# Column scales by ScalarE and VectorE's SBUF products at other places of a recurrence step

## The diff under test

GpSimd: the fetch of three weight pieces moves behind the keys and backward queries of its step, and the column for A's scan goes one scaled state sooner. ScalarE writes the kept boundary column itself, by an exponential of one column of the scan's result, ahead of `EP`; its waits for VectorE's column products before it rewrites `EN` go. VectorE no longer reads `EN` in `scale_columns` and no longer copies its column; A's column products move from behind the first state of a step to ahead of the next step's scan of A, and `mixed` moves from behind the gate product to ahead of the scan of B.

```diff
@@ GpSimd, step
                 queries_backward(l, i - 3)
+                if i == 8:
+                    fetch(("h", l, 3))
+                elif i == 12:
+                    fetch(("qk", l))
+                elif i == 16:
+                    fetch(("nv", l))
                 scaled_forward(l, i, 1)
+                middle(l, "A", i + 2, BA)
                 scaled_forward(l, i, 2)
-                middle(l, "A", i + 2, BA)
...
-                    elif i == 8:
-                        fetch(("h", l, 3))
-                    elif i == 12:
-                        fetch(("qk", l))
-                    elif i == 16:
-                        fetch(("nv", l))
@@ ScalarE, bound_ln and scale_down
                     act.wait_ge(h_pool, (l, "kin" + d, n - 1))
-                    act.wait_ge(h_dve, (l, "g" + d, n - 1))
@@ ScalarE, scale_up
+                edge = 0 if d == "A" else 128
+                fn(sm((26 if d == "A" else 28) + n % 2), C[n % 2][:, edge:edge + 1], AF.Exp)
                 fn(EP[n % 2].rearrange("p (t c) -> p t c", t=4), t4(C[n % 2], 1 if d == "A" else 0, 128), AF.Exp,
                    scale=-1.0).then_inc(*h_act.by((l, "ep" + d, n)))
@@ VectorE, scale_columns
-                edge = EN[:, 0:1] if d == "A" else EN[:, 128:129]
-                keep = sm((26 if d == "A" else 28) + n % 2)
+                at = (26 if d == "A" else 28) + n % 2
                 first = sm(g if d == "A" else g + 3)
                 if n:
-                    tt(first, Ep[:, 511:512] if d == "A" else Ep[:, 0:1], edge, ALU.mult)
-                tt(keep, edge, edge, ALU.max)
+                    tt(first, Ep[:, 511:512] if d == "A" else Ep[:, 0:1], sm(at), ALU.mult)
                 inner = mk_ap(E, 127 if d == "A" else 128, [[128, 3]])
-                tt(sm(g + 1 if d == "A" else g, 3), inner, mk_ap(EN, 0 if d == "A" else 128, [[0, 3]]),
+                tt(sm(g + 1 if d == "A" else g, 3), inner, mk_ap(small, at, [[0, 3]]),
                    ALU.mult).then_inc(*h_dve.by((l, "g" + d, n)))
@@ VectorE, step
                 turned(l, i + 1)
...
+                scale_columns(l, "A", i + 1, EPA)
                 scan(l, "A", i + 2, BA, CA)
...
                 state(l, "B", i - 3, 2)
+                mixed(l, i - 4)
...
                 scan(l, "B", i - 2, BBf, CB)
                 state(l, "A", i + 1, 0)
-                scale_columns(l, "A", i + 2, ENA, EPA)
                 gate_product(l, i - 3)
-                mixed(l, i - 4)
                 state(l, "A", i + 1, 1)
```

More of the change, by code:

```diff
@@ L1661, in scan, with scale_columns @@
                                        op1=ALU.add).then_inc(*h_dve.by((l, "scan" + d, n)))
-            def scale_columns(l, d, n, EN, EP):
+            def scale_columns(l, d, n, EP):
                 if not 0 <= n < 16:
@@ L1800, in step @@
                 queries_forward(l, i)
-                scale_columns(l, "B", i - 3, ENB, EPB)
+                scale_columns(l, "B", i - 3, EPB)
                 state(l, "A", i, 3)
```

## The computation

```python
def _chunk_gated_recurrence(q, k, v, g):
    ...
    b = jnp.cumsum(g, axis=3)
    q_in = q * jnp.exp(b)
    k_in = k * jnp.exp(-b)
    scores = jnp.where(mask, jnp.einsum('bhncd,bhnsd->bhncs', q_in, k_in), 0.0)
    o_intra = jnp.einsum('bhncs,bhnsv->bhncv', scores, v)
    ...
    def step(S, inp):
        ds_n, dec_n, q_n = inp
        o_n = jnp.einsum('bhcd,bhdv->bhcv', q_n, S)
        return dec_n[..., None] * S + ds_n, o_n
    ...
o = _chunk_gated_recurrence(q, k_f, v, g_f) + flip(_chunk_gated_recurrence(flip(q), flip(k_b), flip(v), flip(g_b)))
o = o * lax.rsqrt(jnp.mean(o * o, axis=-1, keepdims=True) + EPS) * norm_g
return o * jax.nn.silu(g_raw)
```

## The kernel as it stood

| | before |
|---|---|
| time, median of 3 | 1915.98 us |
| the profiled execution's own time | 1917.73 us |
| its span (slowest core, core 6) | 1916.2 us |
| spans of the 8 cores | 1906.9 to 1916.2 us |
| TensorE matmul busy | 1734.1 us (90%) |
| VectorE busy | 871.4 us (45%), 1524 instructions |
| ScalarE busy | 782.2 us (41%), 1426 instructions |
| GpSimd busy | 413.8 us (22%), 528 instructions |
| mean granted TensorE clock, core 6 | 0.975 |

### One profiled run, no edit

One profiled execution on the slowest core, in us unless ns is written; L12 is line 12 of the kernel. 1 busy time (PEld: TensorE's weight loads), 2 busy tenths in 40 slices (PEclk: granted clock), 3 DMA queues, 4 the chain that ended last, 5 costly groups with the idle time before them and its releaser, 6 DMA issues.

```text
span 1916.2 us, 29886 instructions; the slowest of 8 cores (1906.9 to 1916.2 us)
## 1 busy us (share of the span) xinstructions
PE 1734.1 (90%) x10376; PEld 836.9 (44%) x10556; DVE 871.4 (45%) x1524; ACT 782.2 (41%) x1426; POOL 413.8 (22%) x528
## 2 busy tenths in 40 slices
PE   3887888999999999999989687789999999999996
PEld 0333444554444444444434344446544444444443
DVE  2456998485522111321155689966762211132213
ACT  2566886574311113111146788755732111131111
POOL 1012786510000000000011288754000000000000
PEclk8998998999999999999999899999999999999998
DMA  9342021073054355444644201113803433555343
GB/s 197 101 77 38 4 38 38 2 172 116 1 88 80 66 124 115 85 70 77 132 94 93 40 1 24 23 33 82 205 1 53 80 68 68 93 125 108 66 76 103
DMA packets 52659, 146.48 MB, mean 76 GB/s; under 512 B 5024, under 2 KB 15520, under 8 KB 50464
## 3 DMA queue, kind: packets, MB, share of 16 engines
q0 software_dynamic: 26000, 89.29, 27.5%
q1 hardware_dynamic: 26512, 55.26, 9.8%
HBM read 214.91 MB, written 18.91 MB: 122 GB/s over the span
## 4 chain that ended last, share of the span: by engine, by line
PE 72%; ACT 8%; issue 8%; DVE 7%; DMA 3%; POOL 1%; another core or an unknown queue 0%; ACTq 0%; DVEq 0%; SPq 0%; POOLq 0%
PE ps L707 41%; PE ps L1162 15%; ACT SCR L1186 6%; PE ps L1107 5%; DVE hT L1560 2%; PE ps L1080 2%; DVE SCR L1560 1%; PE ps L741 1%; PE ps L1084 1%; PE ps L751 1%; PE ps L1053 1%; DVE SCR L1557 1%; ACT mixT L1186 1%; PE ps L1035 1%; DVE XT L1557 1%
## 5 line engine op out<-in xcount | busy, mean ns | idle before, releaser
L707 PE MATMUL ps<-hT,WB 128*128 128x512 bf16 x4201 | 962.0, 385 | 72.2 <-DVE SCR L1560 26.4
L707 PEld LDWEIGHTS ps<-hT,WB 128*128 128x128 bf16 x4320 | 419.2, 99 | 573.8 <-issue 101.0
L1186 ACT ACTIVATE SCR<-ps 128x512 f32<-128x512 f32 (+1 forms) x504 | 291.4, 596 | 621.4 <-PE ps L707 574.2
L1557 DVE TENSOR_TENSOR SCR<-SCR,ps 128x512 bf16<-128x512 f32 x176 | 120.9, 687 | 461.4 <-ACT SCR L1186 461.4
L1162 PE MATMUL ps<-SCR,WB 128*128 128x512 bf16 x1382 | 311.3, 379 | 1.4
L1186 ACT ACTIVATE SCR<-XT 128x512 bf16<-128x512 f32 x144 | 89.2, 629 | 354.2 <-DVE XT L1557 353.6
L1557 DVE TENSOR_TENSOR XT<-XT,ps 128x512 f32<-128x512 f32 x128 | 87.9, 687 | 308.1 <-PE ps L1162 243.4
L1186 ACT ACTIVATE SCR<-SCR 128x512 f32<-128x512 f32 (+2 forms) x356 | 215.3, 626 | 24.5 <-DVE SCR L1660 5.8
L1162 PEld LDWEIGHTS ps<-SCR,WB 128*128 128x128 bf16 x1408 | 137.8, 98 | 166.1
L542 POOL DMA_DIRECT2D WB<-w_gu x44 | 31.5, 718 | 700.3 <-PE ps L707 459.9
L1107 PE MATMUL ps<-mixT,SCR 128*128 128x512 bf16 x500 | 119.3, 379 | 0.5
(11 more groups left out here) (116 smaller groups left out, 1568.1 us busy)
## 6 DMA issues: line engine op xcount, KB each, us to landing
WB<-w_gu POOLq DMA_DIRECT2D x44, 1024.0 KB, 8.8
WB<-w_dn POOLq DMA_DIRECT2D x32, 704.0 KB, 6.6
WB<-w_in POOLq DMA_DIRECT2D x14, 1024.0 KB, 9.6
mixT<-glu SPq DMA_DIRECT2D x32, 270.0 KB, 5.8
XT<-x SPq DMA_DIRECT2D x8, 1024.0 KB, 11.9
x_mid<-XT SPq DMA_DIRECT2D x32, 256.0 KB, 3.3
XT<-x_mid SPq DMA_DIRECT2D x8, 1024.0 KB, 13.0
out<-XT SPq DMA_DIRECT2D x32, 256.0 KB, 2.8
```

The source lines that it names most:

```text
L707: last = eng.matmul(bank[0:n, :], w[:, kc, c0:c0 + n], hT[:, kc, tb(blk)], start=kc == 0, stop=kc == KC - 1)
L1186: return eng.activation(out=out, in_=in_, func=func, **kw)
L1557: return eng.tensor_tensor(out=out, in0=a, in1=b, op=op)
```

## Timing with the edit

Change in run time: -0.44%.

The changed kernel takes 1911.22 us (median of 8 runs; 1907.72 for the one profiled) against 1919.32 us for the kernel before, run again beside it (8 runs). The ratio is 0.9956, with a 95% interval of 0.9941 to 0.9971: 0.44% faster, about 8.4 us. Three of the changed kernel's eight runs took 1938.09 to 2178.48 us, with the cores of one die or of both at a lower granted clock; such runs count in the medians here, and in no ratio and no mean span.

What follows compares the result with a forecast made beforehand. VectorE's order of work was taken to pace the recurrence steps, with TensorE and ScalarE near their limit. Layer 0's 6 us, layer 1's 5 us and under 1 us for weight pieces made about 11 us: 1905 us, range 1893 to 1914.

Steps and rivals of the forecast that it cites:

- Layer 0, forecast 6 us: Layer 0's recurrence steps: VectorE sheds about 0.9 us of a 12 us step; half counted, 0.45 us for 13 full steps.
- Layer 1, forecast 5 us: Layer 1's recurrence steps: gate product up to 1 us sooner, both scans later by the moved work; 0.4 us for 13 steps.
- The first half of the reason: Layer 1: the gate product, which frees the bank for which TensorE idled 1.69 us, comes up to 1 us sooner.
- The step that failed: Mixing product, moved beside GpSimd's shorter column scalings: 0.8 us instead of 1.04 us in layer 0; scans later by moved work.
- The forecast's way to the other side: Both layers: moved products delay scans and keys by 0.5 us a step, column activation delays ScalarE; 1922 us, chance slower 0.06.
- The removed copy: VectorE's recurrence steps: one of three one-column operations per direction goes, about 0.1 us each, 0.2 us a step.
- ScalarE's price for it: ScalarE in the recurrence steps: two added one-column activations, about 0.2 us each by estimate, with 12 us free of 80.
- The weight pieces and the sooner column: GpSimd's part of the change: the prediction named the weight pieces only, at under 1 us.

## Looking back

### Why the prediction was right in its sum and wrong in two of its terms

The main cause of the measured outcome is the move of A's small column products (two, and in the kernel before the copy as a third) out of the place between A's first state and the gate product. There GpSimd's 512-column product held them up (the three took 1.29 us a step by their mean durations in layer 0, and up to 3.8 us in layer 1), and the gate product, for which TensorE waits before its next projection, stood behind them. With that move alone the kernel took 1913.63 us against 1920.22 us (ratio 0.9963, interval 0.9934 to 0.9992); with only that move undone it took 1920.98 us against 1919.9 us (1.0004), with nothing left of the whole change's 0.9956. A wait of ScalarE for these products had to go with the move; in the kernel with only the move undone it stayed out, so it is not where the gain lies. In the profiles the move alone cut TensorE's wait for the gate product in 90 us of layer 1 from 6.9 to 10.2 us to at most 1.0 us, though more than half of that came back as a longer wait for the query product, and the fourteen steps of layer 1 by 7.9 us. About half of the 7.9 us is idle time of TensorE (33.9 to 30.1 us), the other half its matmuls, the same ones, that took 146.8 us for 150.9, at a mean granted clock of 0.96 for 0.93. In layer 0 the move alone was a loss, 2.5 us, since the mixing product took over the wait for GpSimd (1043 to 1490 ns).

The sum: 11 us faster were forecast (0.57%), 8.4 us (0.44%) were measured, and the 1911.22 us lie in the range given.

Layer 0, forecast 6 us (VectorE sheds 0.9 us a step, half of it counted): measured 3.4 us, of which 1.9 in the fourteen steps and 1.4 ahead of them (rounded). The term was mis-sized. VectorE shed 0.58 us: the clash with GpSimd left A's columns (1291 to 408 ns) and the mixing product (1043 to 683), about as forecast, but half of it came back at B's columns, which had not been moved (632 to 1265 ns). The forecast priced the moved operations at their new places and never asked what GpSimd's products would now meet. The step was also taken as 12 us; the starts of B's scans show 11.1 us, and 10.7 after. And the small products were taken as three of one column, where there are two of one column and one of three. The last two steps grew from 14.8 and 12.9 us to 15.4 and 13.5, in all kernels that have the mixing product ahead of B's scan and in no other: 1.2 us a layer.

Layer 1, forecast 5 us (the gate product up to 1 us sooner, less the delay of the scans): measured 2.9 us in the steps. The first half of the reason was right and worth more than was said: 7.9 us with the column move alone, of which the forecast had left out the half that the clock gave. The step that failed is the mixing product, which the forecast counted as a gain with a small set-off. It is a loss: with it put back behind the gate product, and all else changed, the kernel took 1904.32 us (ratio 0.9919), about 7 us less than the changed kernel, and layer 1's steps were 7.6 us shorter for 1.3 us more in layer 0. The forecast's way to the other side, that the moved products delay the scans, was thus real for this one product. A kernel with the product between the two took 1908.06 us; its waits suggest that the delay acts through the scan and through the gate product both, its time does not show it.

The removed copy was put at 0.2 us a step: with the copy back on VectorE the kernel was 3.6 us slower by the medians, 0.14 us for each of 26 full steps. The intervals of the ratios overlap, but the mean span of the eight cores was 2.3 us longer, with standard errors of 0.3 and 0.4 us, so the sign is plain. ScalarE's price for it, estimated at 0.2 us a column, was 0.19 us.

The weight pieces and the sooner column were put at under 1 us: with both undone the time was 1910.40 us, the same within its interval. Behind that stand, in the profiles, 2.3 us gained in layer 0's steps, 4.3 lost in layer 1's, and 4.8 gained outside the steps, for which no run here gives a reason.

In the traces small column products wait for a neighbour's whole product: in the changed kernel B's pair ended 0.08 us behind GpSimd's product, 1.19 us for what takes 0.22 elsewhere, while the gate product, which reads one of its two tensors from PSUM (the memory that TensorE writes), kept its 0.74 to 0.75 us beside such products. The Trainium skill says in SBUF — State Buffer, section "Who interferes with whom", that the port pair shared by VectorE and GpSimd is an exclusive lock, and that a VectorE instruction with two SBUF inputs contends with a GpSimd instruction that reads SBUF, where one with at most one SBUF input does not. The trace agrees with both.

What stays open: the parts do not add up. The column move alone gave 6.6 us, the copy was worth 3.6, GpSimd's order nothing and the mixing product cost 7, which makes 3 us and not 8.4; and the column move is worth 6.6 us by itself and nearly 10 with the other parts in place. So what a part is worth depends on the others, and only the column move was tried by itself. Open too is how the mixing product's loss divides between scan and gate product.

### What to carry to other kernels

When two engines block each other at whole instructions, moving an operation away from its neighbour need not remove the block, it can hand it to the next operation in the list that reads both its inputs from SBUF: here three fifths of what the moved operations shed (1243 ns a step) came back at two others (753 ns). So choose who shall bear it: an operation for which no other engine waits, here the mixing product behind the gate product. It took about 1.5 us there, which cost 1.3 us in all in layer 0, where VectorE is nearly full, and saved 7.6 us in layer 1, where TensorE waits. Price a move by what stands directly behind it on the way to the busiest engine, and test each part of a bundle alone: here one part held most of the gain, and another cost about as much as that part gave.

### What the runs showed of the hardware

- Two VectorE operations on one and three columns took 0.22 us by themselves and 1.19 us when they began inside a GpSimd product of 512 columns; a scan took 1.23 us, and 2.42 us when it began inside a GpSimd scaling and GpSimd's product followed 0.3 us behind the scan's start. Who starts first in the trace does not tell who waits: with the mixing product back a GpSimd scaling of 128 columns began 0.12 us ahead of a scan too, and there the scaling took 1.44 us for its 0.44 and the scan its 1.23:

```profile
1174.16 1.44 POOL L626 TENSOR_SCALAR SCR<-SCR 128x128 bf16<-128x128 f32 x1
1174.28 1.23 DVE L1660 TENSOR_TENSOR_SCAN SCR<-scm_sb,SCR 128x516 f32<-128x516 f32 x1 [0.29 <-POOL SCR L561]
```

- A waiting VectorE operation can be passed over more than once: in the kernel before, the first one-column product of a trio began at 1157.47 us, inside a GpSimd scaling, and ended at 1159.64, behind two products that GpSimd began after it; the whole trio took 3.39 us, where a trio took 0.29 us undisturbed.
- A wait of 2.11 us on TensorE in layer 1 was followed by eight matmuls in 3.21 us instead of 1.89, in a step of 13.6 us on the mean of the cores instead of 12.0, with a granted clock of 0.88 instead of 1.00. So such a wait can cost more than itself. It does not always: on three of the eight cores a wait of 2.03 to 2.10 us at the same place left the clock up and the eight matmuls at 1.89 us. The Trainium skill tells in TensorE: Matmul & The Clock Gate, section "HAM oscillation — how this bites in real kernels", of a kernel in which waits for DMA make TensorE throttle, so that the next tile's matmuls start cold. The traces show that order, a wait and then slow matmuls, on five of the eight cores; here the wait is for VectorE.
